# The h columns of w_in multiplied in two 2x2x2 blocks with seven half products each

### Which function is being tuned?

```python
proj = xn @ w_in                      # (640 x 1024) @ (1024 x 3584)
gb, gc, h, q, k, v, g = jnp.split(proj, cuts, axis=-1)   # 512 columns each
u = gc * h
conv = conv3(u, conv_w)               # three taps along the tokens
y_conv = gb * conv
# then: rope, retention over q, k, v, g; out = concat([y_conv, y_ret]) @ w_out
# then: residual, norm, routing, experts, residual, final norm
```

### What does the change do?

The four pieces of h are taken as two blocks of 256 columns. In each block, K, the tokens and the columns are halved, and the 2x2 product is made of seven half products (p1 to p7) where the plain way has eight. Each half product is four K steps of three matmuls, 128 weight columns by 320 tokens. VectorE makes four sums of normalized activations once (s1 to s4, 128 x 1280 each, with high parts by ScalarE and low parts by VectorE), four sums of weights per block (t1 to t4, 128 x 512 each), and adds the half products up before they are multiplied into u. The high and low parts of each product's weights are made per product (14 times 512 columns where there were 4 times 1024). The pieces of gc and gb are made as before. The loads of one expert's gate and part of its up weights into `extra` are issued later, as the early constants and weight sums now lie there; the exponentials of the decay masks and some small loads stand elsewhere in their engines' order.

```diff
+PLAIN_PIECES = 4
+SEVEN = 7
+BLOCKS = 2
+AFTER_BLOCKS = PLAIN_PIECES + 2 * BLOCKS
+PRODUCTS = [(j, name) for j in range(BLOCKS) for name in ("p1", "p6", "p2", "p7", "p5", "p4", "p3")]
+PLACE = {product: n for n, product in enumerate(PRODUCTS)}
...
+        extra = sb("extra", [P, (KT + EXTRA_UP) * DE])
...
+        s_hi = {n: quarter(2560 * (n - 1)) for n in (1, 2, 3, 4)}
+        s_lo = {n: quarter(2560 * (n - 1) + HALF_K * HALF_TOK) for n in (1, 2, 3, 4)}
+        s_sum = [arena_d[:, HALF_K * HALF_TOK * n:HALF_K * HALF_TOK * (n + 1)].rearrange("p (k t) -> p k t", k=HALF_K) for n in range(2)]
+        t_room = [extra[:, early_w + SL * n:early_w + SL * n + SL] for n in range(5)] + [tail[2][:, 512:1024]]
...
+        def weights_of(j, row, column):
+
+            lo = 2 * QUARTER * (j % 2) + QUARTER * (column - 1)
+            return wide(ADA_FIRST + 1 + j // 2)[:, HALF_K * (row - 1):HALF_K * row, lo:lo + QUARTER]
+
+        def weight_sum(j, n):
+
+            if n == 3:
+                return weights_of(j, 1, 2)
+            return t_room[3 * (j % 2) + (1, 2, 4).index(n)].rearrange("p (k n) -> p k n", k=HALF_K)
+
+
+        sum_done = lambda j, n: 4 + 4 * j + (1, 3, 2, 4).index(n) + 1
+
+        def right_side(product):
+
+            j, name = product
+            of = {"p1": (1, 1), "p2": (2, 1), "p3": (2, 2)}
+            if name in of:
+                return weights_of(j, *of[name]), None
+            n = {"p4": 4, "p5": 1, "p6": 2, "p7": 3}[name]
+            return weight_sum(j, n), n
+
+        def block_part(bufs, o):
+
+            return bufs[(o // 2) % 2][:, HALF_K * QUARTER * (o % 2):HALF_K * QUARTER * (o % 2 + 1)].rearrange("p (k n) -> p k n", k=HALF_K)
+
+        def block_bank(j, name):
+
+            return bank[PLACE[j, name] % 8][:, 0:HALF_TOK]
...
-                if n == ADA_FIRST + 3:
+                if n == ADA_FIRST + 6:
+
+                    sp.wait_ge(w_lo_ready, 3 + PLAIN_PIECES + SEVEN * BLOCKS)
+                    sp.wait_ge(dec_done, 1)
...
+            low_piece(3)
+            for o, product in enumerate(PRODUCTS):
+                pool.wait_ge(w_hi_ready, 3 + PLAIN_PIECES + o + 1)
+                pool.tensor_tensor(block_part(w_lo, o), right_side(product)[0], block_part(w_hi, o), ALU.subtract).then_inc(w_lo_ready, 1)
...
+            def high_sum(turn):
+
+                n = (1, 2, 4, 3)[turn]
+                act.wait_ge(sums_ready, turn + 1)
+                act.activation(s_hi[n], s_sum[turn % 2], ACT.Copy).then_inc(xn_hi_ready, 1)
+
+            def high_product(o):
+
+                act.wait_ge(proj_mm, (2, 3, 4, 4)[o] if o < 4 else PLAIN_PIECES + o - 3)
+                product = PRODUCTS[o]
+                w, n = right_side(product)
+                if n is not None:
+                    act.wait_ge(sums_ready, sum_done(product[0], n))
+                elif o == 0:
+                    landed(act, ADA_FIRST + 1 + product[0] // 2)
+                act.activation(block_part(w_hi, o), w, ACT.Copy).then_inc(w_hi_ready, 1)
...
+            high_sum(0)
+            high_part(3)
+            conv_c_out(0)
+            high_sum(1)
+            conv_c_out(1)
+            act.wait_ge(decay_in, 16 * 3)
+            act.activation(decay[:, 1, :], decay[:, 0, :], ACT.Exp).then_inc(dec_el, 1)
+            high_sum(2)
+            high_sum(3)
+            conv_c_out(2)
+            high_product(0)
+            high_product(1)
+            for o in range(2, SEVEN * BLOCKS):
+                if o == 3:
+                    conv_c_out(3)
+                high_product(o)
+                j, name = PRODUCTS[o - 3] if o >= 3 else (0, "")
+                if name == "p1":
+
+                    act.wait_ge(proj_mm, PLAIN_PIECES + PLACE[j, "p1"] + 1)
+                    if j >= 2:
+                        act.wait_ge(block_read, reads_done(j - 1, "p6"))
+                    act.activation(c11[j % 2], block_bank(j, "p1"), ACT.Copy).then_inc(conv_c_ev, 1)
+                if o == 5:
+                    act.wait_ge(dec_u, 1)
+                    act.activation(decay[:, 3, :], decay[:, 2, :], ACT.Ln).then_inc(dec_el, 1)
+                if o in (10, 12):
+                    masks((o - 10) // 2)
...
-            for n in range(3, CONV_PIECES):
-                pe.wait_ge(w_lo_ready, n + 4)
-                done = (conv_c_ev, conv_h_ev, conv_b_ev)[(n - 2) // CB]
-                pe.wait_ge(done, (n - 2) % CB + 1)
-                w = [as_piece(b[n % 2], n) for b in (w_hi, w_lo)]
+            pe.wait_ge(w_lo_ready, made(3))
+            pe.wait_ge(conv_c_ev, 2)
+            w = [as_piece(b[1], 3) for b in (w_hi, w_lo)]
+            for kt in range(KT):
+                last = conv_step(3, kt, [b[:, kt, :] for b in w])
+            last.then_inc(proj_mm, 1)
+
+
+            halves = (slice(0, HALF_TOK), slice(HALF_TOK, TOK))
+            normed = lambda row, column: [b[:, HALF_K * (column - 1):HALF_K * column, halves[row - 1]] for b in (xn_hi, xn_lo)]
+            left_side = {"p1": normed(1, 1), "p2": normed(1, 2), "p4": normed(2, 2), "p3": [s_hi[4], s_lo[4]],
+                         "p5": [s_hi[1], s_lo[1]], "p6": [s_hi[2], s_lo[2]], "p7": [s_hi[3], s_lo[3]]}
+            for o, (j, name) in enumerate(PRODUCTS):
+                pe.wait_ge(w_lo_ready, 3 + PLAIN_PIECES + o + 1)
+                if o == 0:
+                    pe.wait_ge(conv_c_ev, 1)
+                elif o == 1:
+                    pe.wait_ge(conv_c_ev, CB)
+                elif o == 6:
+                    pe.wait_ge(mod_ev, 4)
+                    pe.wait_ge(col_ready, 4)
+                elif o >= 8:
+                    before = PRODUCTS[o - 8]
+                    if before[1] == "p1":
+                        pe.wait_ge(conv_c_ev, CB + before[0] + 1)
+                    else:
+                        pe.wait_ge(block_read, reads_done(*before))
+                if j == 0 and name in ("p6", "p5", "p7", "p3"):
+                    pe.wait_ge(xn_lo_ready, KT + {"p5": 1, "p6": 2, "p3": 3, "p7": 4}[name])
+                rights = [block_part(b, o) for b in (w_hi, w_lo)]
+                for c in range(HALF_K):
+                    last = split_product(block_bank(j, name), [b[:, c, :] for b in rights], [b[:, c, :] for b in left_side[name]],
+                                         c == 0, c == HALF_K - 1)
+                last.then_inc(proj_mm, 1)
+
+
+            for n in range(AFTER_BLOCKS, CONV_PIECES):
...
+            def low_sum(turn):
+
+                n = (1, 2, 4, 3)[turn]
+                dve.wait_ge(xn_hi_ready, KT + turn + 1)
+                tt(s_lo[n], s_sum[turn % 2], s_hi[n], ALU.subtract).then_inc(xn_lo_ready, 1)
+
+            dve.wait_ge(xn_dve, KT)
+            dve.wait_ge(xn_act, KT)
+            tt(s_sum[0], xnT[:, low_k, second], xnT[:, high_k, second], ALU.add).then_inc(sums_ready, 1)
+            dve.wait_ge(sums_ready, 1)
+            tt(s_sum[1], s_sum[0], xnT[:, low_k, first], ALU.subtract).then_inc(sums_ready, 1)
+            low_sum(0)
+            dve.wait_ge(sums_ready, 2)
+            dve.wait_ge(xn_lo_ready, KT + 1)
+            tt(s_sum[0], xnT[:, high_k, first], s_sum[1], ALU.subtract).then_inc(sums_ready, 1)
+            low_sum(1)
+            dve.wait_ge(xn_lo_ready, KT + 2)
+            tt(s_sum[1], xnT[:, low_k, first], xnT[:, low_k, second], ALU.subtract).then_inc(sums_ready, 1)
+
+            def weight_sums(j):
+
+                if j % 2 == 0:
+                    landed(dve, ADA_FIRST + 1 + j // 2)
+                if j >= 2:
+                    dve.wait_ge(w_lo_ready, 3 + PLAIN_PIECES + PLACE[j - 2, "p4"] + 1)
+                t1, t2, t3, t4 = (weight_sum(j, n) for n in (1, 2, 3, 4))
+                tt(t1, weights_of(j, 1, 2), weights_of(j, 1, 1), ALU.subtract).then_inc(sums_ready, 1)
+                dve.wait_ge(sums_ready, sum_done(j, 1))
+                tt(t3, weights_of(j, 2, 2), weights_of(j, 1, 2), ALU.subtract).then_inc(sums_ready, 1)
+                tt(t2, weights_of(j, 2, 2), t1, ALU.subtract).then_inc(sums_ready, 1)
+                dve.wait_ge(sums_ready, sum_done(j, 2))
+                tt(t4, weights_of(j, 2, 1), t2, ALU.subtract).then_inc(sums_ready, 1)
+
+            weight_sums(0)
+            low_sum(2)
+            low_sum(3)
...
+            def add(out, a, j, name, last=True):
+
+                product_done(j, name)
+                ins = tt(out[j % 2], a[j % 2], block_bank(j, name), ALU.add)
+                if last:
+                    ins.then_inc(block_read, 1)
+                    dve.wait_ge(block_read, reads_done(j, name))
+                else:
+                    then(ins)
+
+            def first_sums(j):
+
+                dve.wait_ge(conv_c_ev, CB + j + 1)
+                add(c12, c11, j, "p6")
+                add(c11, c11, j, "p2")
+
+            def second_sums(j):
+
+                add(c21, c12, j, "p7")
+                add(c22, c21, j, "p5", last=False)
+                add(c12, c12, j, "p5")
+
+            def last_sums(j):
+
```

(162 more changed lines are left out.)

9 lines of the change are left out of this document (4 added, 5 removed).

### What does the profiler show before the change?

The page is one execution under the profiler, slowest core; times in us unless marked ns, Lnnn a source line. Parts: engine busy times, 40 slices in busy tenths (PEclk is TensorE's granted clock), DMA queues, the critical chain, the costliest instruction groups (busy, mean ns, idle before and its releaser), DMA issues.

```text
span 652.7 us, 9020 instructions
## 1 busy us (share of the span) xinstructions
PE 595.6 (91%) x3679; PEld 424.8 (65%) x3679; DVE 323.7 (50%) x650; ACT 154.0 (24%) x298; POOL 154.7 (24%) x125
## 2 busy tenths in 40 slices
PE   3799999999999999999999798999999878887875
PEld 3569999988888876744788696555555434444421
DVE  1443117816070326736977864455456655254347
ACT  5234532113223213346221111101101000100123
POOL 0041642333432300013620111222212211111200
PEclk9989999999999999999999889999999998899999
DMA  7985640753303059987961989999999999999984
GB/s 268 386 320 194 219 162 1 264 193 124 113 17 130 0 176 372 382 296 273 340 215 75 390 316 381 416 419 417 420 418 415 421 419 414 422 419 416 402 346 175
DMA packets 53452, 188.42 MB, mean 289 GB/s; under 512 B 6000, under 2 KB 6184, under 8 KB 42272
## 3 DMA queue, kind: packets, MB, share of 16 engines
q1 hardware_dynamic: 45176, 166.33, 65.5%
q0 software_dynamic: 7264, 18.86, 7.7%
q10 hardware_dynamic: 968, 2.63, 1.1%
HBM read 172.28 MB, written 21.79 MB: 297 GB/s over the span
## 4 chain that ended last, share of the span: by engine, by line
PE 72%; DMA 16%; DVE 6%; SPq 2%; ACT 2%; issue 1%; DVEq 0%; POOLq 0%; ACTq 0%
DMA ring<-in_w_up_e 12%; PE bank L1227 12%; PE bank L1228 11%; PE bank L1229 11%; PE bank L1581 10%; PE bank L1601 5%; PE bank L1443 3%; PE bank L1186 3%; SPq L564 2%; PE bank L1203 2%; PE bank L1526 2%; PE bank L1573 2%; DMA arena_cd<-expert_in_rows,idx 1%; PE bank L1463 1%; PE bank L1281 1%; PE bank L1706 1%
## 5 line engine op out<-in xcount | busy, mean ns | idle before, releaser
L1581 PE MATMUL bank<-ring,arena_ab 128*64 128x256 f32 x336 | 78.1, 386 | 12.4 <-DMA ring<-in_w_up_e 12.0
L753 POOL TENSOR_TENSOR w_lo<-ring,w_hi 128x1024 fp32r<-128x1024 f32 x25 | 61.3, 2453 | 109.8 <-ACT w_hi L940 109.8
L1585 PE MATMUL bank<-ring,arena_ab 128*64 128x256 f32 x336 | 78.1, 386 | 0.0
L1581 PEld LDWEIGHTS bank<-ring,arena_ab 128*64 128x64 f32 x336 | 45.9, 139 | 45.7 <-DMA ring<-in_w_up_e 18.0
L1751 DVE TENSOR_TENSOR arena_ab<-arena_ab,bank 64x256 f32<-64x256 f32 x32 | 19.4, 607 | 104.8 <-ACT arena_ab L1123 104.7
L1227 PE MATMUL bank<-arena_ab_r,w_hi 128*128 128x320 f32 x192 | 61.6, 321 | 3.7 <-DVE xn_lo L1751 3.6
L1227 PE MATMUL bank<-w_hi,arena_ab_r 128*128 128x512 f32 x160 | 63.3, 396 | 0.0
L1228 PE MATMUL bank<-w_lo,arena_ab_r 128*128 128x512 f32 x160 | 62.9, 393 | 0.0
L1229 PE MATMUL bank<-w_hi,xn_lo 128*128 128x512 f32 x160 | 62.8, 392 | 0.0
L861 POOL DMA_INDIRECT expert_out_rows<-arena_ab,row_out x31 | 31.5, 1016 | 129.7 <-DVE arena_ab L1751 123.9
L1228 PE MATMUL bank<-xn_lo,w_hi 128*128 128x320 f32 x192 | 59.4, 310 | 0.0
(11 more groups left out here) (319 smaller groups left out, 1111.6 us busy)
## 6 DMA issues: line engine op xcount, KB each, us to landing
ring<-in_w_ada SPq DMA_DIRECT2D x11, 2048.0 KB, 12.6
ring<-in_w_down_e SPq DMA_DIRECT2D x21, 1024.0 KB, 23.9
ring<-in_w_gate_e SPq DMA_DIRECT2D x21, 1024.0 KB, 21.0
ring<-in_w_up_e SPq DMA_DIRECT2D x21, 1024.0 KB, 23.9
ring<-in_w_in SPq DMA_DIRECT2D x6, 2048.0 KB, 8.4
arena_ab<-in_w_down_e SPq DMA_DIRECT2D x15, 512.0 KB, 24.8
expert_out_rows<-ring SPq DMA_DIRECT2D x1, 5120.0 KB, 21.8
x<-in_w_gate_e SPq DMA_DIRECT2D x5, 1024.0 KB, 25.9
```

Source lines behind the costliest of these rows:

```text
L753: pool.tensor_tensor(as_piece(w_lo[p_ % 2], p_), piece_of(w, p_), as_piece(w_hi[p_ % 2], p_), ALU.subtract).then_inc(w_lo_ready, 1)
L1581: pe.matmul(bank[2 + p_][0:BLK, 0:DE], lhs, w_gate(s)[:, kt, :], start=(kt == 0), stop=(kt == KT - 1))
L1585: last = pe.matmul(bank[2 + p_][BLK:2 * BLK, 0:DE], lhs, up_rows(s, kt), start=(kt == 0), stop=(kt == KT - 1))
```

### What were the times without the change?

| what | value |
|---|---|
| time, median of 3 runs | 655.53 us (654.91 to 659.09) |
| the profiled execution | 655.16 us, its span 652.7 us, granted TensorE clock 0.983 of full speed |
| busy share of the span | PE 91%, DVE 50%, ACT 24%, POOL 24% |
| chain that ended last | PE 72%, DMA 16%, DVE 6% |
| from 70 to 100 us: busy | PE 30.00 us, DVE 4.95, ACT 13.18, POOL 14.63 |
| the same stretch: granted clock | 1.00 |

### What was predicted before the run?

TensorE was taken to set the pace where the change acts, with the added work mostly beside its path. 655.5 - 3.5 (fewer matmuls) + 0.6 (gaps) = 652.6 us, range 650.5 to 656.5.

### Did it help?

Run time went up by 0.78%.

The changed kernel took 660.88 us (median of 7 runs, 657.70 to 664.76) where the kernel before took 656.97 us in the runs beside it (654.91 to 659.09): ratio 1.0078, 95% interval 1.0051 to 1.0104. So it is slower by 0.8%, outside the range and on the other side of what was forecast. The profiled execution took 664.0 us, its span 662.2 us, with a granted TensorE clock of 0.961 (0.983 before). These two executions lie 9.5 us apart in span, where the medians lie 3.9 us apart: the profiled one of the changed kernel is the second longest of its seven runs.

What follows compares the result with a forecast made beforehand.

Steps and rivals of the forecast that it cites:

- TensorE's saving: h products in the block stage: 168 half-product matmuls for 192, 24 fewer, 3.5 us off TensorE.
- The gaps in the block stage: TensorE gaps at the entry to the blocks and at the first gb piece, allowed 0.6 us together.
- The rival that was named: Block stage: GpSimd passes slow to 2.3 us beside busy VectorE, 7.6 us over TensorE's need, about 660 us; no separate chance.
- a gain in the projection passes on to the end: From projection to end: everything to the routing follows TensorE, expert weight loads start earlier too; net 652.6 us.
- the weight load that it named: Later chain through expert weights: loads wait for ring slots to come free, so should start earlier too; no size given.

### Why was the prediction wrong?

**Main cause, shown.** The kernel became slower because 24 fewer matmuls moved the text of TensorE's program. Behind the last expert the program jumps over a block. With the text 39 instructions earlier this jump took 6.33 us instead of 0.47, and TensorE waited 5.6 us instead of 1.8 before the last sums. In the four traces with a short jump (0.46 to 0.47 us) an instruction packet began about 3 us ahead of it; in the four with a long one (5.54 to 6.78 us) the last packet lay some 22 us back, and the next began 3 to 4 us into the jump. That the jump waits for this packet is read from that order. With 39 satisfied waits put in, which only move the text back, the changed kernel took 655.34 us instead of 660.88, ratio to the kernel before 0.9998 (0.9975 to 1.0021). With 217 such waits put into the kernel before, it took 660.86 us where it otherwise takes 655.6, ratio 1.0043 (1.0007 to 1.0079). The Trainium skill says on the page "Runtime: NRT & Kernel Launch", section "Instruction fetch mechanics", that instructions are loaded in blocks of 16 KiB, 256 instructions, and that a taken branch whose target is not among the loaded ones waits for a transfer; the profile agrees, with 30 packets of together 0.49 MB, 16 KB each, on that queue, and with the long jumps.

**What followed from it.** TensorE idled from 625 to 631 us, the granted clock fell (means of 0.68, 0.83 and 0.71 up to 650 us, where it was 1.00 before), and the first twelve matmuls behind the wait took 4.50 us for 2.85. From the start of the last sums to the end of the span it was 31.6 us, where it was 27.9. Together with the wait's extra 3.8 us that is 7.5 of the 9.5 us by which the profiled execution is longer. Not all of the lower clock comes from the wait: with the text moved back the twelve matmuls took 2.85 us, but the clock was 0.83 and 0.81 from 631 to 650 us too, and the sums took 30.1 us to the end. Beside that execution the wait and what is behind it cost 3.8 and 1.5 us, near the 5.5 us between the two medians.

**TensorE's saving: right.** 24 matmuls at 0.147 us were put at 3.5 us. With just these left out of the kernel before, the projection ended 3.8 us earlier.

**The gaps in the block stage: mis-sized.** The waits of TensorE at the entry to the blocks and at the first piece behind them were put at 0.6 us, with GpSimd at 1.24 us per pass of 512 columns. The projection ended only 0.7 us earlier than in the kernel before (0.9 with the text moved back), so the gaps and entries cost about 2.7 us. A pass of GpSimd took up to 2.6 us while VectorE made sums, and a 128x8 operation of VectorE 1.2 us where it was 0.30. The rival that was named, GpSimd slowed beside a busy VectorE to 2.3 us in every pass, had the mechanism; but only some passes were slowed (mean about 1.58 us), so TensorE still took 1.76 us for most products, and the bill was 2.1 us more than allowed, not 7.6. With the sums cut to one column a pass took 1.31 us, TensorE did not wait, and the projection ended 2.5 us earlier than in the changed kernel. With 2.7 us in this term the forecast would have been 654.7 us; with the text moved back the kernel took 655.34. The Trainium skill states on "SBUF — State Buffer", section "SBUF: two separate sides", that beside a GpSimd operation that reads SBUF a VectorE operation with two inputs there competes for a shared pair of ports, which is locked for a whole instruction while the other engine is blocked; the trace agrees, with VectorE's sum of 1280 columns at 3.69 us, which is 2.2 us over its 1.49 us, beside a GpSimd pass of 2.42 us.

**The step that failed: that a gain in the projection passes on to the end.** The prediction followed the work through routing and expert weights, said that the weight loads would start earlier too, and never asked what else a shorter program changes. In place of that, the weight load that it named began 1.8 us later, and the jump in the moved text cost 3.8 us more of waiting before the last sums. The saving alone, 24 matmuls left out with nothing added, had a wait of 4.9 us too in its trace, with a jump of 5.54 us, and ended at a ratio of 1.0007. Eight left out, without the long wait, gave 1.7 us less.

**What stays open.** In the changed kernel's trace the clock was also lower from 330 to 400 us (0.85, 0.93 before), and the first expert's rows landed 2.4 us later. With the text moved back it was 0.93 again and they landed at 402.7; with more matmuls instead, and no wait at the end, it was 0.85. In the three traces with 0.85 there (the third has the 24 matmuls left out of the kernel before) it took 165.0 to 165.4 us from the projection's end to the first expert's rows, in the five others 160.4 to 162.5; so this stretch can take about 3 us of a gain with or without the wait at the end. No run isolated this. Nor is it shown why two of the twelve runs of the kernel before with 217 waits were as fast as without them.

### What carries over to other kernels?

A change of some matmuls moves all the program text behind it, and where the program jumps late, the time can move by more than the change saves (here 5.5 us against 3.5): look for a wait that "issue" ends, ask the trace how long the jump itself took (6.33 us against 0.47 here), and put the count back with satisfied waits before judging the change. Before work is given to VectorE beside GpSimd, price the passes of both as taking turns where both read SBUF: here that made 2.7 us of a bill put at 0.6.

### What was not expected of the hardware?

- A jump behind the last expert took 5.54 to 6.78 us in four traces in which the instruction packet came late, and 0.46 to 0.47 us in the four others; in the changed kernel this made 3.8 us more of waiting, with the transfer queues full (DMA share 1.00 from 625 to 631 us), and TensorE started at 630.64, behind the window from 628 to 630 us in which the packet began.
- TensorE paid no visible price for satisfied waits: with 217 of them among the q, k, v and g products the projection ended at 241.17 us, without them at 241.37.
- A 128x8 operation of VectorE took 1.20 to 1.25 us beside GpSimd's passes, where one took 0.30 us before.
